# The dt columns with stationary weights and streaming tokens, in two tiles of the array

**Profiler page.** The page is one execution under the profiler, slowest core; times in us unless marked ns, Lnnn a source line. Parts: engine busy times, 40 slices in busy tenths (PEclk is TensorE's granted clock), DMA queues, the critical chain, the costliest instruction groups (busy, mean ns, idle before and its releaser), DMA issues.

```text
span 1250.6 us, 14337 instructions; the slowest of 8 cores (1239.4 to 1250.6 us)
## 1 busy us (share of the span) xinstructions
PE 1026.3 (82%) x5944; PEld 607.4 (49%) x5944; DVE 472.7 (38%) x804; ACT 319.4 (26%) x395; POOL 72.1 (6%) x79
## 2 busy tenths in 40 slices
PE   4699999999999999999999899977666785565555
PEld 2168676766766776676676667513111251110000
DVE  3114233333334645566555655302000015643433
ACT  3123323233236432354434443101000031000001
POOL 0000000000000000000000000000000015332220
PEclk8659999999999979999999998756555575666565
DMA  9989999999999959999999999998999999999997
GB/s 290 343 287 300 324 344 318 317 344 335 339 345 346 312 177 335 336 329 327 333 339 338 336 339 341 341 342 309 340 347 339 339 345 325 340 342 330 341 342 274
DMA packets 56656, 408.55 MB, mean 327 GB/s; under 512 B 6288, under 2 KB 6288, under 8 KB 7312
## 3 DMA queue, kind: packets, MB, share of 16 engines
q1 hardware_dynamic: 47088, 339.50, 80.0%
q0 software_dynamic: 9216, 67.11, 15.6%
q10 hardware_dynamic: 288, 1.03, 0.3%
HBM read 407.35 MB, written 0.26 MB: 326 GB/s over the span
## 4 chain that ended last, share of the span: by engine, by line
PE 54%; DMA 35%; DVE 5%; ACT 3%; issue 3%; POOL 0%; SPq 0%; DVEq 0%; ACTq 0%; POOLq 0%
PE heavy_sum L564 30%; PE front L564 18%; DMA ring<-peer_up,expert_u 11%; PE side L564 5%; DMA ring<-w_out 5%; DMA ring<-w_brc 4%; DMA ring<-w_brb 3%; DMA ring<-w_v 3%; DMA ring<-w_q 3%; ACT w_hi L883 3%; DMA ring<-w_x 2%; DMA ring<-w_query 2%; DMA ring<-w_k 1%; DVE xc L1243 1%; DMA x_then_values<-window 1%
## 5 line engine op out<-in xcount | busy, mean ns | idle before, releaser
L564 PE MATMUL heavy_sum<-n_parts,w_hi 128*128 128x512 f32 x1152 | 296.0, 411 | 30.4 <-ACT w_hi L883 30.4
L564 PEld LDWEIGHTS heavy_sum<-n_parts,w_hi 128*128 128x128 f32 x1152 | 222.0, 198 | 82.2 <-issue 36.9
L1019 DVE TENSOR_TENSOR w_lo<-ring,w_hi 128x2048 fp32r<-128x2048 f32 x72 | 165.1, 2293 | 137.8 <-ACT w_hi L883 136.6
L564 PE MATMUL front<-ring,n_own 128*32 128x512 f32 (+1 forms) x1216 | 187.5, 638 | 17.1 <-DMA ring<-w_q 11.5
L564 PEld LDWEIGHTS heavy_sum<-n_parts,w_lo 128*128 128x128 f32 x1152 | 149.1, 193 | 5.7
L564 PE MATMUL heavy_sum<-n_parts,w_lo 128*128 128x256 f32 x1152 | 150.6, 284 | 0.0
L883 ACT ACTIVATE w_hi<-ring 128x2048 fp32r<-128x2048 f32 x72 | 137.1, 1904 | 32.4 <-DMA ring<-w_v 17.6
L564 PEld LDWEIGHTS front<-ring,n_own 128*32 128x32 f32 (+1 forms) x1216 | 49.1, 121 | 124.1 <-issue 91.4
L847 ACT ACTIVATE parts<-front 128x512 f32<-128x512 f32 x58 | 34.2, 590 | 259.4 <-PE front L564 259.3
L875 ACT ACTIVATE half_sum<-heavy_sum 128x256 f32<-128x256 f32 x72 | 27.5, 382 | 253.1 <-PE heavy_sum L564 253.1
L564 PEld LDWEIGHTS front<-constants_sb,parts 128*128 128x128 f32 x464 | 73.4, 241 | 21.0 <-issue 20.6
(11 more groups left out here) (216 smaller groups left out, 687.3 us busy)
## 6 DMA issues: line engine op xcount, KB each, us to landing
ring<-w_x SPq DMA_DIRECT2D x40, 1024.0 KB, 13.7
ring<-w_z SPq DMA_DIRECT2D x32, 1024.0 KB, 10.7
ring<-w_brc SPq DMA_DIRECT2D x32, 1024.0 KB, 19.1
ring<-w_q SPq DMA_DIRECT2D x16, 1024.0 KB, 19.8
ring<-w_k SPq DMA_DIRECT2D x16, 1024.0 KB, 12.8
ring<-w_c SPq DMA_DIRECT2D x16, 1024.0 KB, 11.1
ring<-w_v SPq DMA_DIRECT2D x16, 1024.0 KB, 13.2
ring<-w_hid SPq DMA_DIRECT2D x16, 1024.0 KB, 11.4
```

The lines of the kernel that those rows point to most:

```text
L564: return nc.tensor.matmul(o, l, r, start=start, stop=stop, skip_group_check=True)
L1019: v.tensor_tensor(w_lo[n % RING][:, :], ring[n % RING][:, :], w_hi[d % 2][:, :].bitcast(F32), ALU.subtract).then_inc(lo_done, 1)
```

**Starting point.**

| what | value |
|---|---|
| time, median of 3 | 1255.04 us (1254.68 to 1259.48) |
| the profiled execution's time, and its span on the slowest core | 1252.61 us, 1250.6 us |
| TensorE busy, weight loads busy | 1026.3 us (82%), 607.4 us (49%) |
| VectorE, ScalarE busy | 472.7 us (38%), 319.4 us (26%) |
| moved by DMA | 408.55 MB, mean 327 GB/s |
| chain that ended last | TensorE 54%, DMA 35% |

**Reference program.**

```python
u = n @ w_in                                   # n: 256 tokens x 2048 features
z, xbc, dt = jnp.split(u_c, [SSD_WIDTH, SSD_WIDTH + SSD_XBC], axis=-1)
...
dt = jax.nn.softplus(dt.astype(jnp.float32) + dt_bias.astype(jnp.float32))
a = -jnp.exp(a_log.astype(jnp.float32))
...
da = (dt_c * a.reshape(SSD_GROUPS, SSD_HPG)).transpose(0, 3, 4, 1, 2)
xdt = xs * dt_c[..., None]
a_cs = jnp.cumsum(da, axis=-1)
```

**Change tried.** The roles in the dt sums are exchanged. The 64 weight columns of a contraction tile are stationary, and all 256 tokens stream. Even contraction tiles add up in partitions 0 to 63 of the side bank, odd ones in partitions 64 to 127. VectorE copies the two halves to SBUF. After the next projection a new event, `dt_turn`, adds the halves and turns them to tokens in partitions, with one call for each block of 128 tokens; `stacked[64]` is a constant of 128 x 64 that has a one where the row modulo 64 is the column. The bias, the softplus and what follows come behind that event, and `decay_sums` one slot later.

```diff
         if kind == "dt":
             at(slot, "dt", 0)
-            at(slot + 2, "decay_sums", 0)
+            at(slot + 1, "dt_turn", 0)
+            at(slot + 3, "decay_sums", 0)
...
-                    for b in range(TB):
-                        for k in range(KD):
-                            last = mm(o[:, b * SSD_HEADS:(b + 1) * SSD_HEADS], nT[:, k, b * P:(b + 1) * P],
-                                      ring[n % RING][:, k * SSD_HEADS:(k + 1) * SSD_HEADS], k == 0, k == KD - 1)
+                    for k in range(KD):
+
+                        at = SSD_HEADS * (k % 2)
+                        last = mm(o[at:at + SSD_HEADS, 0:T], ring[n % RING][:, k * SSD_HEADS:(k + 1) * SSD_HEADS], nT[:, k, :],
+                                  k < 2, k >= KD - 2)
                     last.then_inc(side_done, 1)
...
+                    elif kind == "dt_turn":
+                        pe.wait_ge(side_read, SIDE_OF["dt", 0] + 1)
+                        o = side_bank(event)
+                        for b in range(TB):
+                            last = mm(o[:, b * SSD_HEADS:(b + 1) * SSD_HEADS], half_sum[0][:, b * P:(b + 1) * P],
+                                      stacked[SSD_HEADS], True, True)
+                        last.then_inc(side_done, 1)
...
-                    elif kind == "dt":
+                    elif kind == "dt_turn":
 
                         step(nc.scalar.activation(a_exp[:, :], col(V_ALOG, SSD_HEADS), ACT.Exp))
                         act.wait_ge(dt_in, 1)
...
                     elif kind == "dt":
+                        o = await_side(event)
+                        v.tensor_copy(half_sum[0][:, :], o[:, 0:T]).then_inc(side_read, 1)
+                    elif kind == "dt_turn":
                         o = await_side(event)
                         v.tensor_tensor(dt_u[:, :, :], o[:, 0:TB * SSD_HEADS].rearrange("p (b h) -> p b h", b=TB),
```

More of the change, by code:

```diff
@@ L222 @@
 GATHERS = [e for e in PLAN if e[0] in ("expert_down", "expert_up")]
-SIDE_USES = {"dt": 1, "decay_sums": 1, "decay": 1, "scores": 1, "vturn": 1, "cumulate": 2, "attend": 1, "cb": 1, "xturn": 1,
+SIDE_USES = {"dt": 1, "dt_turn": 1, "decay_sums": 1, "decay": 1, "scores": 1, "vturn": 1, "cumulate": 2, "attend": 1, "cb": 1, "xturn": 1,
              "ssd": 1, "ssd_norm": 1, "ffn_norm": 1, "key_scores": 1, "tokens": 1, "final": 1}
```

**Predicted.** TensorE was taken to set the pace around the change, with its gain limited by transfers. Between about 3 us and 6 us or more, 4 us was taken: 1255.0 - 4.0 = 1251.0 us, range 1246.5 to 1256.0.

**After the run.** New time over old: 0.9947, so faster.

The changed kernel took 1248.26 us (median of 21 runs, lowest 1246.92), the kernel before 1257.03 us beside it (lowest 1251.14). The ratio is 0.9947, 95% interval 0.9925 to 0.9969, which is 6.7 us of 1255 (4 to 9 us by the interval). The predicted time was 1251.0 us.

The account below looks back on a forecast made before the run.

Parts of the forecast that it names:

- the 3 us worked out for it: TensorE's remaining gain after dt sums, cm projection and turn, if the clock rises at the same moment: about 3 us.
- The work in the array: dt sums: 13.9 us become 7.0 at half clock, plus 0.6 for the turn; 6.3 us saved at an unchanged clock.
- The clock: TensorE's granted clock still rises at about 89 us, inside the cm projection, so about 3 us of gain remain.
- The clock takes part of it back: With dt ending at 77.8, cm does 11.2 of its 14.0 us at half clock, ending near 90.5 instead of 94.0.
- the second case: If denser streaming raises the clock earlier than about 89 us, 6 us or more remain, limited by the transfers.
- The cap by the transfers: TensorE's saving lets loads restart earlier, up to about 5.4 us of transfers not made in 80 to 95 us.
- The Softplus chain behind the cm projection: The Softplus chain moves behind the cm projection, beside the first k tile, which should hide it; no size given.
- The way to a slower time: TensorE starves sooner at the load holding the chain 17.55 us, the clock falls, some 4 us lost beyond gain: 1259 us.

**Why the prediction was right, and where a step was wrong.**

The time fell into the range (1246.5 to 1256.0 us), and the direction was right, but the gain was 6.7 us and 4 us had been taken; a change within 0.5% had been given 0.69 and a gain above that 0.24, and the measured gain is 0.53%, with an interval on both sides of that border. The main cause of the gain is TensorE's clock. With the weights stationary and the tokens streaming, the granted clock rose from 0.50 to 1.00 inside the dt sums, some 13 us earlier than before. When the old sums were kept and only preceded by a burst of the new form, the same old matmuls took 7.36 us instead of 13.89. When the tokens streamed through one 64-wide tile of the array instead of two, TensorE reached the first k tile (the heavy one behind the cm projection) 6.5 us earlier than before, against 9 us in the changed kernel. The mean span of undisturbed cores (those not held at a lower clock) fell by 5.1 us with a standard error of 1.1, against 6.2 us in the changed kernel. At half clock these calls would have saved nothing: they would have taken about 14 us, an estimate from the cm projection. That the time still came so near was in part luck: TensorE's lead was three times the 3 us worked out for it, and the transfers let only some 6 to 7 us of it through.

- **The work in the array: right.** The new sums were costed from the cm projection, which already had two 64-wide tiles side by side, at 3.5 us at full clock or 7.0 us at half. They took 6.25 us with the rise near their end, 4.9 to 6.25 us over the eight cores; made twice on a core that was at full clock throughout, they took 3.6 us each time. The turn was estimated at 0.6 us and took 0.66. The Trainium skill, "TensorEngine Tiling (Array Packing)", section "When to Use Tiling", recommends this swap with two column tiles when the streamed side has 64 columns; the trace agrees in that the sums went from 13.89 to 6.25 us, but most of the time saved in the kernel did not need the tiles: with streaming in one tile, the sums took 8.69 us, and the mean span of undisturbed cores was 1242.6 us (1247.7 before, 1241.5 with the tiles).

- **The clock: the step that failed.** "The clock takes part of it back" was the step: the rise was kept at about 89 us, so that 3 us remained of 6.3, and the earlier rise stood only as the second case. It was the other way round: the clock gave more. It rose at about 76 us, so that the cm projection, which the change does not touch, took 7.09 us instead of 8.96. TensorE reached the first k tile 9 us earlier, not 3. The trace before held a hint that was not used: TensorE had unbroken records through the old sums, 13.89 us at 0.50, with its weight loads busy all the time (5.00 of 5.00 us in the first two lines below), and on each of the eight cores the clock rose only after the streaming cm projection had begun. The Trainium skill, "TensorE: Matmul & The Clock Gate", Part 1, says that the default state is throttled and that activity releases the throttle. The rise with the streaming calls agrees with that; a reading by which any busy stretch of TensorE is enough does not agree with the 13.89 us at 0.50, and the measurement decides.

Stretches of the kernel before, core 7 (us, then busy time of TensorE, of its weight loads, of VectorE, ScalarE and GpSimd, then the granted clock, the DMA share and GB/s):

```profile
70.00:75.00 5.00, 5.00 (x25) 5.00 (x25) 0.00 (x0) 1.82 (x3) 0.00 (x0) 0.50 1.01 344
75.00:80.00 5.00, 5.00 (x25) 5.00 (x25) 0.00 (x0) 0.00 (x0) 0.00 (x0) 0.50 1.00 352
...
105.00:110.00 5.00, 5.00 (x48) 3.09 (x51) 1.40 (x3) 2.18 (x2) 0.00 (x0) 1.00 0.67 247
```

- **The cap by the transfers: right, but sized a little small.** TensorE's lead was to count only up to the transfers that had not been made while the ring was full, 5.4 us in 80 to 95 us. With those missed in 105 to 110 us (share 0.67, so 1.65 us), which the prediction left out, it is 7.1 us on the slowest core. Over all eight cores the mean DMA share from 70 to 110 us was 0.82 to 0.89 before, that is 4.4 to 7.2 us of transfers not made, and 0.99 to 1.00 after. After the change TensorE waited for a k tile near 103 us on seven of the eight cores (0.65 to 1.73 us). TensorE's lead of 9 us was worth 6.7 us of time. When the new sums were made twice, 2.9 us more work, the mean span of undisturbed cores stayed within its error (1242.0 us, against 1241.5); when 14 of their 16 contraction tiles were left out, which put TensorE 2.8 us further ahead, it stayed too (1241.4 us).

- **The Softplus chain behind the cm projection: right, with nothing to spare.** It was to be hidden beside the first k tile. On the slowest core the second k tile started at 91.14 us with no idle time before it; but ScalarE began that tile's `w_hi` right behind the chain, at 89.19 us, and ended it at 91.09.

- **The way to a slower time: seen, but small.** TensorE was to starve sooner at a load that already set the pace, lose the clock there, and lose some 4 us by it. At that load it waited 3.74 us instead of 2.32, the clock fell in the wait (before, only inside the k tile behind it), and that tile took 8.09 us instead of 7.41. On core 0 the clock also fell after the wait of 1.73 us at 101.95 us, so that a k tile's first part took 5.49 us instead of 3.9. What these 0.7 and 1.6 us cost in time was not tested; the span of core 0 was 1238.2 us, against 1243.7 before.

What stays open is which property of the streaming calls raises the clock: they differ from the old ones in the columns streamed, in the width of the stationary side and in their order, and these were not varied one by one. The traces are of one execution for each kernel.

**What to carry to other kernels.**

Where the profile shows TensorE busy without a break at half clock, with weight loads busy all the time, look at what kind of matmuls they are before you cost a replacement at that clock: here the streaming form brought the clock up where the old form had not, and that sped up what followed. Then look for the next limit at once: a lead of 9 us on TensorE was worth 6.7 us here, about the transfers that it had held up (7.1 us on the slowest core, the sum of one minus the DMA share over the stretches in which the ring was full).

**What was not expected of the hardware.**

- The old form did not raise the clock in 13.89 us, on any of eight cores, but did not lower it either: behind a burst of the new form it ran its 7.36 us at a granted clock of 1.00.
- Adding 5.9 us of unused matmuls ahead of the old sums made the kernel's first k tile start 2.6 us earlier, counted from the first dt call.
- The clock at which the sums begin is not the same in every execution: it was 0.50 on all eight cores of both kernels, but on one core of the run with the new sums made twice it had risen to 1.00 at about 66 us, inside the last q projection, and there the 16 records just ahead of the sums took 1.97 us instead of 3.62.
